# The three additions of each modulation step on GpSimd instead of VectorE

## The chip, the cores and the metric

The kernel runs on one core of a Trainium2 chip. The metric is the device time of one execution in microseconds (us); runs are compared by their median. The core's engines work side by side, each through its own list of instructions in order, and meet only at semaphores: TensorE (PE; its weight loads are PEld), VectorE (DVE), ScalarE (ACT), GpSimd (POOL), and SyncE (SP), which here issues most transfers. In the views a letter q behind an engine's name is its queue, where transfers are issued.

## The reference, cut to what matters

Two transformer blocks, one after the other, on 512 tokens of width 1024 in float32. The first ends with a gated feed-forward layer; the second begins with a vector of modulation:

```python
    hf = rms_norm(x, norm_ffn[l])
    gate, up = jnp.split(hf @ w_ffn_in[l], 2, axis=-1)          # 1024 x 5632
    x = x + (jax.nn.silu(gate) * up) @ w_ffn_out[l]             # 2816 x 1024
return rms_norm(x, norm_final)
...
def adaln(cond, w_mod, b_mod):                                  # w_mod: 1024 x 6144
    return jnp.split(jax.nn.silu(cond) @ w_mod + b_mod, N_MOD, axis=-1)
...
sh1, sc1, g1, sh2, sc2, g2 = adaln(c[:, None, :], p['w_mod'], p['b_mod'])
csh1, csc1, cg1, csh2, csc2, cg2 = adaln(c_ctx[None, None, :], p['w_mod'], p['b_mod'])
```

Of the second call only csh1 and csc1 are read later, a third of its columns. The modulation doesn't depend on the first block at all.

## The kernel before

**Layers and units.** Every layer with weights is cut into units that are numbered through the whole program and use two buffers in turn. For each unit SyncE loads the raw weights (w_raw), ScalarE rounds them to a high part (w_hi, L624), VectorE takes the rest as a low part (w_lo = w_raw - w_hi, L1071), and TensorE forms three products for each tile: high by high, high by low, low by high (L1678 to L1680). While TensorE works at one unit, ScalarE and VectorE split the weights of the next.

**The feed-forward passes.** The hidden width of 2816 is taken in two halves: up0 (11 units of 48 matmuls), down0 (8 units of 33), up1 (11), down1 (8). Behind an up unit VectorE scales gate and up out of PSUM (sg, af: L1454, L1455), ScalarE takes silu, VectorE multiplies (L1458), ScalarE rounds to a_hi, and VectorE subtracts to a_lo. Behind a down unit VectorE adds the result to xT (L1289, in down1 L1483). In down1 ScalarE then takes two squares of it (sq, sq_fin: L911, L912), which VectorE adds up (sqacc, sqacc_fin: L1487) for the norms that follow.

**The modulation beside them.** A vector times a matrix is done here without the weight buffers, in 32 steps, one beside each unit from the third of up0 to the fourth of down1. GpSimd loads w_mod in 24 chunks of 256 columns (1 MB each) into two buffers, mod_raw. The first eight chunks serve two steps, one for c and one for c_ctx; the others serve one. In a step

- ScalarE multiplies the chunk's eight rows of 128 by silu(c), one activation each, into mod_tmp, 128 x 8 x 256 (L751). There is one mod_tmp.
- VectorE adds the eight parts to one in three additions of 1024, 512 and 256 columns (L1244, L1246, L1250). The last writes mod_acc, which has two buffers.
- One unit later ScalarE rounds mod_acc to mod_high (L742), VectorE subtracts to mod_low (L1080), and TensorE sums both over the partitions with two matmuls against a matrix of -1 (L1750, L1751), the totals. They stand within the unit's own matmuls: after 42 of 48 in an up unit, after 27 of 33 in a down unit.
- Two units later VectorE takes the totals out of PSUM (L1235, L1239) into mod_cols.

The functions `mod_multiply` (ScalarE) and `mod_sum` (VectorE) are called once per unit with its name and number. `mod_step_in(name, i, lag)` gives the step that belongs to the unit, or to the one before it (lag 1) or two before it (lag 2). In both functions the part for lag 1 comes first and the step's own part last; ahead of them each engine splits the weights of the next unit, and behind them it takes up the results of this unit. ScalarE begins a step only when the step before it is added up (`act.wait_ge(mod_step, 3 * j)`). The names of units that carry a step are

```python
        MOD_STEPS = [(c, vec) for c in range(8) for vec in range(2)] + [(c, 0) for c in range(8, MOD_CHUNKS)]
        MOD_UNITS = [("up0", i) for i in range(2, FH)] + [("down0", i) for i in range(KT)] + \
            [("up1", i) for i in range(FH)] + [("down1", i) for i in range(6)]
```

so that steps 9 to 16 belong to down0 and steps 28 to 31 to down1. The fifth unit of down1 forms the vectors of the context and the sixth all others (`context_vectors`, `mod_vectors`).

GpSimd's list holds, in this order: the relative position table at the start, the 24 chunk loads (L2192), the spills of the queries (L2199), and, in the attention of the second block, the bias builds (L2208) and the scaling of scores (L2215).

Of the kernel before, what the change touches and what calls it, by code (L numbers as in the profile page):

```python
# [9 lines left out]
ALU = mybir.AluOpType  # L10
# [79 lines left out]
def at(x, n=1):  # L90
    return bass.ds(x, n)
# [24 lines left out]
def program(nc, t, consts, out):  # L116
# [4 lines left out]
    with ctx:  # L121
        base = 16512

        def place(name, off, shape, dt=F32):
            return nc.alloc_sbuf_tensor_at(name, shape, dt, offset=base + 4 * off)
# [93 lines left out]
        mod_tmp = place("mod_tmp", G + 8192, [P, KT, 256])  # L219
        mod_acc = [place(f"mod_acc{b}", G + 11776 + 256 * b, [P, 256]) for b in range(2)]  # L220


        MOD_CHUNKS = 24
        MOD_STEPS = [(c, vec) for c in range(8) for vec in range(2)] + [(c, 0) for c in range(8, MOD_CHUNKS)]
# [7 lines left out]
        def mod_step_in(name, i, lag=0):  # L232

            j = MOD_UNITS.index((name, i)) - lag if (name, i) in MOD_UNITS else -1
            return j if 0 <= j < len(MOD_STEPS) else None
# [58 lines left out]
        def bank(n, cols=512):  # L294
            return ps[:, n, 0:cols]

        def sem(name):
            return ctx.enter_context(nc.semaphore(name))
# [29 lines left out]
        silu_c_done, mod_mul, mod_step, mod_ps, mod_sb, mod_vec = (sem(n) for n in (  # L328
            "silu_c_done", "mod_mul", "mod_step", "mod_ps", "mod_sb", "mod_vec"))
        mod_in = [sem(f"mod_in{b}") for b in range(2)]  # L330
        mod_hi, mod_lo, mod_diag_done, mod_ext = sem("mod_hi"), sem("mod_lo"), sem("mod_diag_done"), sem("mod_ext")
# [733 lines left out]
        def _(dve):  # L1065
            v = nc.vector
# [12 lines left out]
            def low(out, full, high):  # L1079
                return v.tensor_tensor(out, full, high.bitcast(F32), ALU.subtract)  # L1080
# [39 lines left out]
            b, n, _, _ = tab["v"]  # L1120
# [7 lines left out]
            b, n, _, _ = tab["qk"]  # L1128
            for i in range(n):
                s = (b + i) % 2  # L1130
                next_split("qk", i, s, i == n - 1)
                for m in range(2):
                    j = 2 * i + m
# [15 lines left out]
            b, n, _, _ = tab["gates"]  # L1149
# [20 lines left out]
            b, n, _, _ = tab["conv_in"]  # L1170
            dve.wait_ge(cu_zero, 1)
            for i in range(n):
                s = (b + i) % 2
                next_split("conv_in", i, s, i == n - 1)
                c = cu[:, i % 2, :]
# [11 lines left out]
            b, n, _, _ = tab["conv_gate"]  # L1187
# [13 lines left out]
            b, n, _, _ = tab["branch"]  # L1201
            dve.wait_ge(sig_done, KT)
            for i in range(n):
# [5 lines left out]
                for m in range(2):  # L1209
                    j = 2 * i + m  # L1210
# [3 lines left out]
                for m in range(2):  # L1214
                    j = 2 * i + m
                    dve.wait_ge(br_step, j + 1)
                    v.tensor_tensor(mg[:, m, :], mg[:, m, :], mt[:, m, :], ALU.add).then_inc(mg_done, 1)
                for m in range(2):
                    j = 2 * i + m
# [4 lines left out]
            def mod_sum(name, i):  # L1224

                j = mod_step_in(name, i, 1)
                if j is not None:
                    dve.wait_ge(mod_hi, j + 1)
                    low(mod_low[j % 2][:, :], mod_acc[j % 2][:, :], mod_high[j % 2][:, :]).then_inc(mod_lo, 1)
                j = mod_step_in(name, i, 2)  # L1230
                if j is not None:
                    c, vec = MOD_STEPS[j]
                    o = 48 * vec + 2 * c
                    dve.wait_ge(mod_ps, j + 1)
                    v.scalar_tensor_tensor(mod_diag[:, :, :], bank(4 + j % 2, 256).rearrange("p (o n) -> p o n", o=2), -1.0,  # L1235
                                           ident.rearrange("p (o n) -> p o n", o=1).to_broadcast([P, 2, P]),
                                           ALU.mult, ALU.mult).then_inc(mod_diag_done, 1)
                    dve.wait_ge(mod_diag_done, j + 1)
                    v.tensor_reduce(mod_cols[:, o:o + 2], mod_diag[:, :, :], AX.X, ALU.add).then_inc(mod_ext, 1)  # L1239
                j = mod_step_in(name, i)  # L1240
                if j is None:
                    return
                dve.wait_ge(mod_mul, j + 1)
                v.tensor_tensor(mod_tmp[:, 0:4, :], mod_tmp[:, 0:4, :], mod_tmp[:, 4:8, :], ALU.add).then_inc(mod_step, 1)  # L1244
                dve.wait_ge(mod_step, 3 * j + 1)
                v.tensor_tensor(mod_tmp[:, 0:2, :], mod_tmp[:, 0:2, :], mod_tmp[:, 2:4, :], ALU.add).then_inc(mod_step, 1)  # L1246
                dve.wait_ge(mod_step, 3 * j + 2)
                if j >= 2:
                    dve.wait_ge(mod_ps, j - 1)
                v.tensor_tensor(mod_acc[j % 2][:, :], mod_tmp[:, 0, :], mod_tmp[:, 1, :], ALU.add).then_inc(mod_step, 1)  # L1250

            def context_vectors():

# [65 lines left out]
            b, n, _, _ = tab["mem_k"]  # L1319
            for i in range(n):  # L1320
# [8 lines left out]
                for m in range(2):  # L1329
                    j = 2 * i + m  # L1330
# [96 lines left out]
            for i in range(4):  # L1427
                dve.wait_ge(pe_done, o0 + i + 1)
                for m in range(2):
                    x = xT[:, 2 * i + m, :]  # L1430
# [40 lines left out]
            b, n, _, _ = tab["down1"]  # L1471
# [99 lines left out]
            b, n, _, _ = tab["na_qkv"]  # L1571
            for i in range(n):
# [37 lines left out]
                j = 2 * (i % 4)  # L1610
# [556 lines left out]
        @block.gpsimd  # L2167
        def _(pool):

            pool.memset(rpb_pad[:, :, :], 0.0).then_inc(rpb_zero, 1)  # L2170
            pool.wait_ge(rpb_zero, 1)
            pool.dma_start(rpb_pad[:, :, 17:48], t["l0_na_rpb_2"].rearrange("h a c -> (h a) c")
                           .rearrange("(p o) c -> p o c", o=2)).then_inc(rpb_in, 16)
            pool.dma_start(bass.AP(rpb_scr, TABLE, [[COPY + 1, 16], [1, 16]]), rpb_pad[0:16, 0, 0:16]).then_inc(rpb_copy, 16)
            pool.wait_ge(rpb_in, 16)
            scr = rpb_scr.ap()
            with pool.Fori(0, 16, 1) as c:
                pool.dma_start(scr[at(c * (COPY + 1), TABLE)].rearrange("(p n) -> p n", p=120),
                               rpb_pad[:, :, :].rearrange("p o c -> p (o c)")).then_inc(rpb_copy, 16)
            pool.wait_ge(rpb_copy, 16 * 17)  # L2180
            for row in range(GRID_H):
                pool.dma_start(bias_scr[row], bass.AP(rpb_scr, 16 + (7 - row) * 48, [[COPY, 16], [PITCH, NA_HEADS], [1, GRID_H * 48]])
                               ).then_inc(rpb_out, 16)

            w_mod = t["l0_w_mod_2"].rearrange("(k p) n -> p k n", p=P)
            pool.wait_ge(mo_lo, 2 * MEM_HEADS)
            for c in range(MOD_CHUNKS):
                if c >= 2:  # L2190
                    pool.wait_ge(mod_mul, sum(1 for x, _ in MOD_STEPS if x <= c - 2))
                pool.dma_start(mod_raw[c % 2][:, :, :], w_mod[:, :, 256 * c:256 * c + 256]).then_inc(mod_in[c % 2], 16)  # L2192


            b, n, _, _ = tab["na_qkv"]
            for j in range(4):
                pool.wait_ge(hn_lo, 4 + j + 1)
                for x, src in enumerate((q_hi, q_lo)):
                    pool.dma_start(q_scr[x, 256 * j:256 * j + 256, :].rearrange("(m p) n -> p m n", p=P),  # L2199
                                   src[:, 2 * j:2 * j + 2, :].bitcast(F32)).then_inc(q_spill if j < 3 else q_spill_last, 16)  # L2200

            def build_bias(head, kind):

                if kind == 0:
                    pool.wait_ge(gb_in[head % 2], 16 * (head // 2 + 1))
                w = cst[:, C_WIN + 32 * kind:C_WIN + 32 * kind + 32].rearrange("p (o j) -> p o j", o=1).to_broadcast([P, 8, 32])
                x0 = 16 - 8 * kind
                r = pool.tensor_tensor(bias[head % 2][:, kind, :].rearrange("p (i j) -> p i j", i=8), w, gb[head % 2][:, :, x0:x0 + 32],  # L2208
                                       ALU.subtract)
                if kind == 2:  # L2210
                    r.then_inc(bias_done, 1)

            def normalise(g):
                pool.wait_ge(ns_rden, g + 1)
                pool.tensor_tensor(sc[:, g % 4, :], sc[:, g % 4, :], na_rden[:, g % 4:g % 4 + 1].to_broadcast([P, 512]),  # L2215
                                   ALU.mult).then_inc(ns_norm, 1)

            pool.wait_ge(vc_ps, 4)
            for head in range(2):
                pool.memset(bias[head][:, 3, :], 0.0)  # L2220
                for kind in range(3):
                    build_bias(head, kind)
            normalise(0)
            normalise(1)
            for g in range(NA_G):
                if 1 < g + 1 < NA_G:
                    normalise(g + 1)
                head, tau = divmod(g, 4)
                if tau and head + 2 < NA_HEADS:
                    if tau == 1:  # L2230
                        pool.wait_ge(ns_max, 4 * head + 4)
                    build_bias(head + 2, tau - 1)
# [21 lines left out]
```

## Time and profile before

| | us |
|---|---|
| median of three runs | 1688.94 |
| lowest and highest | 1687.02, 1689.52 |
| profiled execution | 1689.44 |
| its span, first to last instruction | 1687.5 |
| TensorE busy | 1633.3 (97%) |
| VectorE busy | 980.0 (58%) |
| ScalarE busy | 768.1 (46%) |
| GpSimd busy | 143.1 (8%) |

Busy times are sums over the whole span, in which many stages follow one another; a matmul counts until its modelled end, so that two that overlap in the engine show longer than the spacing of their starts. What sets the pace is read from a single stage: from the idle time that its engines show, and from what ended it.

### The profile page before, as it was taken

The numbers are of one execution on the slowest core, as the hardware profiler recorded it, in microseconds if no ns is written. First come the engines' busy times: TensorE is split into PE (matmuls) and PEld (weight loads), VectorE is DVE, ScalarE is ACT, GpSimd is POOL, SyncE is SP. The second block draws the span as 40 slices with busy tenths as digits, with TensorE's granted clock in tenths as the row PEclk, the third lists the DMA queues.
The fourth block names the chain that finished last, engine by engine and source line by source line (L and its number), as shares of the span: only waits on it lengthen the run. The fifth ranks groups of instructions, "written<-read, shape, count | busy, mean of one in ns | idle before, by whom it ended". The sixth has DMA issues, their size and how long they took to land.

```text
span 1687.5 us, 22049 instructions
## 1 busy us (share of the span) xinstructions
PE 1633.3 (97%) x8706; PEld 1389.6 (82%) x8706; DVE 980.0 (58%) x1280; ACT 768.1 (46%) x1094; POOL 143.1 (8%) x177
## 2 busy tenths in 40 slices
PE   7999999999999999999999999989999899999998
PEld 6888888889898788888877888988887788888887
DVE  5345554566555577777777667437874655335543
ACT  4234433244444355655665378426772333223320
POOL 3000000000000000000000000127860000000000
PEclk8999999999999999999999999998999899999999
DMA  8321123324333254475553222499743132333332
GB/s 261 92 75 52 50 75 100 131 96 135 113 101 125 77 148 135 136 217 177 181 165 113 76 76 98 148 291 242 185 113 100 51 98 84 103 100 99 92 89 81
DMA packets 263750, 205.87 MB, mean 122 GB/s; under 512 B 7828, under 2 KB 249855, under 8 KB 263663
## 3 DMA queue, kind: packets, MB, share of 16 engines
q1 hardware_dynamic: 249518, 165.03, 33.4%
q0 software_dynamic: 9152, 33.28, 5.9%
q10 hardware_dynamic: 4992, 6.34, 1.3%
q8 instruction: 62, 1.02, 0.3%
q14 instruction: 26, 0.21, 0.0%
HBM read 187.10 MB, written 20.66 MB: 123 GB/s over the span
## 4 chain that ended last, share of the span: by engine, by line
PE 84%; DVE 6%; ACT 5%; DMA 2%; issue 1%; SPq 1%; POOL 1%; ACTq 0%; POOLq 0%; DVEq 0%
PE ps L1678 26%; PE ps L1680 25%; PE ps L1679 25%; DVE w_lo L1071 2%; ACT w_hi L624 2%; PE ps L2082 2%; PE ps L1811 1%; SPq L408 1%; POOL sc L2215 1%; ACT mod_tmp L751 1%; PE ps L2074 1%; PE ps L2075 1%; ACT np_hi L1032 1%; DVE np_lo L1080 0%; DVE q_lo L1523 0%
## 5 line engine op out<-in xcount | busy, mean ns | idle before, releaser
L1678 PE MATMUL ps<-h_hi,w_hi 128*128 128x512 f32 x960 | 376.3, 392 | 4.6 <-DVE h_lo L1499 2.5
L1679 PE MATMUL ps<-h_lo,w_hi 128*128 128x512 f32 x960 | 374.4, 390 | 0.0
L1680 PE MATMUL ps<-h_hi,w_lo 128*128 128x512 f32 x960 | 374.3, 390 | 0.0
L1071 DVE TENSOR_TENSOR w_lo<-w_raw,w_hi 128x2048 fp32r<-128x2048 f32 (+1 forms) x136 | 290.5, 2136 | 118.8 <-ACT w_hi L624 118.5
L624 ACT ACTIVATE w_hi<-w_raw 128x2048 fp32r<-128x2048 f32 (+1 forms) x136 | 242.3, 1782 | 118.6 <-PE ps L1680 113.6
L1678 PEld LDWEIGHTS ps<-h_hi,w_hi 128*128 128x128 f32 x960 | 180.6, 188 | 43.6 <-DVE w_lo L1071 3.2
L1680 PEld LDWEIGHTS ps<-h_hi,w_lo 128*128 128x128 f32 x960 | 180.5, 188 | 38.1
L1679 PEld LDWEIGHTS ps<-h_lo,w_hi 128*128 128x128 f32 x960 | 180.7, 188 | 36.3
L1678 PE MATMUL ps<-xg_hi,w_hi 128*128 128x512 f32 x352 | 137.5, 391 | 2.4 <-DVE w_lo L1071 2.4
L1680 PE MATMUL ps<-xg_hi,w_lo 128*128 128x512 f32 x352 | 137.2, 390 | 0.0
L1679 PE MATMUL ps<-a_lo,w_hi 128*128 128x512 f32 x352 | 137.1, 389 | 0.0
L1679 PE MATMUL ps<-xg_lo,w_hi 128*128 128x512 f32 x352 | 137.0, 389 | 0.0
L751 ACT ACTIVATE mod_tmp<-mod_raw,small 128x256 f32<-128x256 f32 x256 | 105.4, 495 | 0.0
L2192 POOL DMA_DIRECT2D mod_raw<-in_l_w_mod x24 | 21.3, 886 | 834.6 <-DVE h_lo L1080 494.7
L1678 PEld LDWEIGHTS ps<-xg_hi,w_hi 128*128 128x128 f32 x352 | 66.1, 188 | 15.7 <-DVE w_lo L1071 2.8
L1680 PEld LDWEIGHTS ps<-xg_hi,w_lo 128*128 128x128 f32 x352 | 66.1, 188 | 14.0
L1679 PEld LDWEIGHTS ps<-a_lo,w_hi 128*128 128x128 f32 x352 | 66.1, 188 | 13.2
L1679 PEld LDWEIGHTS ps<-xg_lo,w_hi 128*128 128x128 f32 x352 | 66.1, 188 | 13.0
L2215 POOL TENSOR_TENSOR sc<-sc,small 128x512 f32<-128x512 f32 x64 | 66.7, 1042 | 36.9 <-DVE small L1513 36.9
L1678 PE MATMUL ps<-an_hi,w_hi 128*128 128x512 f32 x176 | 68.7, 390 | 0.9 <-DVE w_lo L1071 0.9
L1678 PE MATMUL ps<-a_hi,w_hi 128*128 128x512 f32 x176 | 68.7, 390 | 0.0
L1680 PE MATMUL ps<-a_hi,w_lo 128*128 128x512 f32 x176 | 68.6, 390 | 0.0
(331 smaller groups left out, 3073.5 us busy)
## 6 DMA issues: line engine op xcount, KB each, us to landing
mod_raw<-in_l_w_mod POOLq DMA_DIRECT2D x24, 1024.0 KB, 7.4
w_raw<-in_w_ffn_in SPq DMA_DIRECT2D x44, 512.0 KB, 4.9
w_raw<-in_l_ffn_w_up SPq DMA_DIRECT2D x44, 512.0 KB, 4.5
w_raw<-in_w_in SPq DMA_DIRECT2D x40, 512.0 KB, 5.1
w_raw<-in_l_na_w_qkv SPq DMA_DIRECT2D x24, 512.0 KB, 4.5
w_raw<-in_w_mem_kv SPq DMA_DIRECT2D x16, 512.0 KB, 3.9
qd<-q_scr SPq DMA_DIRECT2D x32, 256.0 KB, 4.4
w_raw<-in_w_ffn_out SPq DMA_DIRECT2D x16, 384.0 KB, 3.7
```

The lines of the kernel that those rows point to most:

```text
L408: eng.dma_start(to[r], src[64 * r + span[tau]:64 * r + span[tau] + 32, 0:4, :].bitcast(F32)).then_inc(done, 16)
L624: act.activation(whi[s][:, 0:size], raw[s][:, 0:size], ACT.Copy).then_inc(w_hi, 1)
L751: last = act.activation(mod_tmp[:, k, :], mod_raw[c % 2][:, k, :], ACT.Copy, scale=silu_c[:, 8 * vec + k:8 * vec + k + 1])
L1032: act.activation(np_hi[:, g % 2, :], bank(prob_bank(g)), ACT.Copy).then_inc(np_h, 1)
L1071: v.tensor_tensor(wlo[s][:, 0:size], raw[s][:, 0:size], whi[s][:, 0:size].bitcast(F32), ALU.subtract).then_inc(w_lo, 1)
L1678: mm(o, w_h, x_h, start=first, stop=False, **kw)
L1679: mm(o, w_h, x_l, start=False, stop=False, **kw)
L1680: return mm(o, w_l, x_h, start=False, stop=last, **kw)
L1811: last = mm(z[:, zat[n] + (j - n) * P:zat[n] + zlen[n]], w, s[:, zat[j]:zat[j] + zlen[j]], start=False, stop=j == TT - 1, skip_group_check ...
L2082: last = nc.tensor.transpose(bank(prob_bank(g))[:, c * P:c * P + P], sc[:, g % 4, c * P:c * P + P], ident)
L2192: pool.dma_start(mod_raw[c % 2][:, :, :], w_mod[:, :, 256 * c:256 * c + 256]).then_inc(mod_in[c % 2], 16)
L2215: pool.tensor_tensor(sc[:, g % 4, :], sc[:, g % 4, :], na_rden[:, g % 4:g % 4 + 1].to_broadcast([P, 512]), ALU.mult).then_inc(ns_norm, 1)
```

## The change

The three additions of a step move from VectorE's list to GpSimd's, with their waits. GpSimd's loop, which ran over the chunks and only loaded them, now runs over the steps: it waits for the step's multiplication, issues the load of the chunk after the next where this step was the last to read its buffer, and then adds. Loads 2 to 23 are issued behind the same multiplications as before. On VectorE the reader of mod_diag gets a wait of its own for the reduction of the step before.

```diff
@@ mod_sum, VectorE
                     dve.wait_ge(mod_ps, j + 1)
+                    if j:
+                        dve.wait_ge(mod_ext, j)
                     v.scalar_tensor_tensor(mod_diag[:, :, :], ...
...
-                j = mod_step_in(name, i)
-                if j is None:
-                    return
-                dve.wait_ge(mod_mul, j + 1)
-                v.tensor_tensor(mod_tmp[:, 0:4, :], mod_tmp[:, 0:4, :], mod_tmp[:, 4:8, :], ALU.add).then_inc(mod_step, 1)
-                dve.wait_ge(mod_step, 3 * j + 1)
-                v.tensor_tensor(mod_tmp[:, 0:2, :], mod_tmp[:, 0:2, :], mod_tmp[:, 2:4, :], ALU.add).then_inc(mod_step, 1)
-                dve.wait_ge(mod_step, 3 * j + 2)
-                if j >= 2:
-                    dve.wait_ge(mod_ps, j - 1)
-                v.tensor_tensor(mod_acc[j % 2][:, :], mod_tmp[:, 0, :], mod_tmp[:, 1, :], ALU.add).then_inc(mod_step, 1)
...
@@ GpSimd
-            for c in range(MOD_CHUNKS):
-                if c >= 2:
-                    pool.wait_ge(mod_mul, sum(1 for x, _ in MOD_STEPS if x <= c - 2))
+
+            def load_chunk(c):
+
                 pool.dma_start(mod_raw[c % 2][:, :, :], w_mod[:, :, 256 * c:256 * c + 256]).then_inc(mod_in[c % 2], 16)
+            load_chunk(0)
+            load_chunk(1)
+            for j, (c, vec) in enumerate(MOD_STEPS):
+                pool.wait_ge(mod_mul, j + 1)
+                if (vec == 1 or c >= 8) and c + 2 < MOD_CHUNKS:
+                    load_chunk(c + 2)
+                pool.tensor_tensor(mod_tmp[:, 0:4, :], mod_tmp[:, 0:4, :], mod_tmp[:, 4:8, :], ALU.add).then_inc(mod_step, 1)
+                pool.wait_ge(mod_step, 3 * j + 1)
+                pool.tensor_tensor(mod_tmp[:, 0:2, :], mod_tmp[:, 0:2, :], mod_tmp[:, 2:4, :], ALU.add).then_inc(mod_step, 1)
+                pool.wait_ge(mod_step, 3 * j + 2)
+                if j >= 2:
+                    pool.wait_ge(mod_ps, j - 1)
+                pool.tensor_tensor(mod_acc[j % 2][:, :], mod_tmp[:, 0, :], mod_tmp[:, 1, :], ALU.add).then_inc(mod_step, 1)
```

## Rows read from the trace of the kernel before

**Rows 1.** Tile mod_tmp, all: durations ns min/median/max, first and last start us

```profile
L751 ACT ACTIVATE mod_tmp<-mod_raw,small x256: 492/494/502, 586.5 to 903.2; 128x256 f32<-128x256 f32 x128
L1244 DVE TENSOR_TENSOR mod_tmp<-mod_tmp x32: 1224/1226/1227, 589.8 to 903.7; 128x1024 f32<-128x1024 f32 x32
L1246 DVE TENSOR_TENSOR mod_tmp<-mod_tmp x32: 691/692/694, 591.0 to 905.0; 128x512 f32<-128x512 f32 x32
L1250 DVE TENSOR_TENSOR mod_acc<-mod_tmp x32: 424/425/428, 591.8 to 905.7; 128x256 f32<-128x256 f32 x32
```

**Rows 2.** The table by stage: down0, then the first units of down1

```profile
core 0: us, PE busy (x) PEld busy (x) DVE busy (x) ACT busy (x) POOL busy (x), PEclk, DMA share, GB/s
...
685.50:752.00 66.50, 66.40 (x300) 54.84 (x299) 51.82 (x71) 44.84 (x90) 5.28 (x6) 1.00 0.61 187
...
872.00:910.00 38.00, 33.25 (x147) 26.32 (x145) 29.02 (x42) 25.30 (x50) 1.77 (x2) 1.00 0.42 132
```

**Rows 3.** The chain of waits, in down1: start us, us, what

```profile
882.31 3.21 ACT mod_tmp L751 x8
...
887.87 0.69 DVE xT L1483
...
889.83 1.27 ACT w_hi L624
891.40 3.21 ACT mod_tmp L751 x8
```

**Rows 4.** Timeline of TensorE, the totals of steps 9, 15, 16, 28: start, us

```profile
696.49 0.28 PE L1750 MATMUL ps<-mod_high,cstr 128*128 128x256 f32 x1
...
742.97 0.28 PE L1750 MATMUL ps<-mod_high,cstr 128*128 128x256 f32 x1
...
754.12 0.28 PE L1750 MATMUL ps<-mod_high,cstr 128*128 128x256 f32 x1
...
884.06 0.39 PE L1750 MATMUL ps<-mod_high,cstr 128*128 128x256 f32 x1 [1.07 <-DVE mod_low L1080]
```

**Rows 5.** Groups of GpSimd by shape: busy us, mean ns, idle before

```profile
L2215 POOL TENSOR_TENSOR sc<-sc,small 128x512 f32<-128x512 f32 x64 | 66.7, 1042 | 36.9 <-DVE small L1513 36.9
L2208 POOL TENSOR_TENSOR bias<-cst,gb 128x256 f32<-128x256 f32 x48 | 37.2, 778 | 0.7 <-DMA gb<-bias_scr 0.7
```

**Rows 6.** Timelines of GpSimd and VectorE, attention stage; all w_lo splits

```profile
1120.48 0.74 POOL L2208 TENSOR_TENSOR bias<-cst,gb 128x256 f32<-128x256 f32 x1 [0.68 <-DMA gb<-bias_scr]
...
1121.47 2.59 DVE L1071 TENSOR_TENSOR w_lo<-w_raw,w_hi 128x2048 fp32r<-128x2048 f32 x1 [1.12 <-ACT w_hi L624]
...
1121.87 2.78 POOL L2208 TENSOR_TENSOR bias<-cst,gb 128x256 f32<-128x256 f32 x1
...
L1071 DVE TENSOR_TENSOR w_lo<-w_raw,w_hi x136: 1618/2292/2587, 15.3 to 1664.3; 128x2048 fp32r<-128x2048 f32 x104, 128x1408 fp32r<-128x1408 f32 x32
```

**Rows 7.** Timeline of GpSimd: start us, us, instruction, idle before and its releaser

```profile
1.55 0.92 POOL L2172 DMA_DIRECT2D rpb_pad<-in_l_na_rpb  x1 [0.49 <-POOL rpb_pad L2170]
...
690.35 0.88 POOL L2192 DMA_DIRECT2D mod_raw<-in_l_w_mod  x1 [20.88 <-ACT mod_tmp L751]
...
1049.51 0.72 POOL L2199 DMA_DIRECT2D q_scr<-q_hi  x1 [162.82 <-DVE q_lo L1080]
```

**Rows 8.** Timelines of ScalarE and VectorE around the steps

```profile
686.46 0.40 ACT L742 ACTIVATE mod_high<-mod_acc 128x256 fp32r<-128x256 f32 x1
686.76 3.30 ACT L751 ACTIVATE mod_tmp<-mod_raw,small 128x256 f32<-128x256 f32 x8
...
694.55 0.42 DVE L1080 TENSOR_TENSOR mod_low<-mod_acc,mod_high 128x256 fp32r<-128x256 f32 x1
...
849.94 3.29 ACT L751 ACTIVATE mod_tmp<-mod_raw,small 128x256 f32<-128x256 f32 x8
...
860.25 0.40 ACT L742 ACTIVATE mod_high<-mod_acc 128x256 fp32r<-128x256 f32 x1
```

## The prediction

> **What bounds the kernel now.** I read the table by stage first, then the chain of waits, then the timelines engine by engine. The modulation's multiplications run from 586.5 to 903.2 us [rows 1]. In down0 (685.5 to 752) TensorE is busy for 66.40 of 66.50 us [rows 2]: there it sets the pace, and VectorE's additions are hidden under matmuls. From 872 to 910 us, the first units of down1, it is busy for 33.25 of 38.00 us. The reader should see 4.75 us missing there, and in the chain of waits who holds it up: multiplication on ScalarE, additions and xT update on VectorE, squares and w_hi split on ScalarE, next multiplication, 9.09 us round (891.40 - 882.31) [rows 3]. TensorE shows the same wait, 1.07 us before the totals at 884.06 [rows 4].
>
> TensorE's own pace comes from the totals' starts: six periods from 696.49 to 742.97 are 46.48 us, 7.75 us for a down unit. The first totals of up1 follow 11.15 us later, at 754.12; an up unit is longer [rows 4]. So down0 runs at TensorE's 7.75 us, an up layer at about 11.1, and down1 at 9.09 instead of 7.75.
>
> **The change, part by part.**
>
> *Removed from VectorE.* Per step 1.226 + 0.692 + 0.425 = 2.34 us, 32 times: 75.0 us [rows 1]. In up0, down0 and up1 this is worth nothing, since TensorE never waits for it. In down1 the xT update no longer stands behind the additions. Were nothing put in their place, four rounds could shrink from 9.09 to 7.75 us: 5.4 us at most. The 4.75 us of idle say about the same.
>
> *Added to GpSimd.* Three additions of 128x1024, 128x512 and 128x256. GpSimd's own rows are 1042 ns for a 128x512 product and 778 ns on average for a 128x256 subtraction, 0.74 us for a single one [rows 5, 6]. Lower bound: the line through 0.74 and 1.04 gives 1.64 for 1024 columns, sum 1.64 + 1.04 + 0.74 = 3.42 us. Upper bound: the 256-column price in proportion, 0.74 x 7 = 5.2 us. I take the 512-column price in proportion for the first two, and 0.65 (between 0.52 and 0.74) for the last: 2.08 + 1.04 + 0.65 = 3.77 us, since 512 columns is the nearest in size to the two that weigh most. Against VectorE's 2.34 us this is 1.4 us more per step. The Trainium skill (GPSIMD Engine Reference, section 3.1) gives 4497 ns for an addition of 2048 columns; an estimate from it in proportion is 3.93 us, by which the result would be about 1 us later; no run here shows such an addition.
>
> *Waits of GpSimd for itself.* Two inside each step. The nearest row is a transfer behind a fill, 0.49 us [rows 7], but a transfer also shows 0.30 behind ScalarE (690.35 against a multiplication ended at 690.06 [rows 8]), so about 0.19 of it is the wait. VectorE's own is about 0.03. I take 0.15 each, 0.30 per step, with bounds 0.03 and 0.30 each.
>
> *Moved.* The chunk load now stands ahead of the additions on GpSimd: 0.30 us to wake, 0.88 us to issue [rows 7]. The other 22 loads keep their trigger, so transfers start no earlier. Behind a blocked GpSimd stand only additions and later loads; the spills of the queries come 163 us after the last load [rows 7]. The new wait for mod_ext on VectorE is for a reduction done one unit before: nothing. The wait for mod_ps that moves with the last addition is for totals two steps back: nothing either.
>
> **The new ring.** mod_tmp has one buffer, so step j + 1 multiplies only after step j is added up, and mod_high stands ahead of it on ScalarE. Multiplication 3.29 [rows 8], wake 0.10, additions 3.77, their waits 0.30, wake of ScalarE 0.06, mod_high 0.30 (686.46 to 686.76 [rows 8]): 7.82 us without a load; with one, 0.30 + 0.88 - 0.10 more: 8.90 us. Before, it was 3.29 + 0.04 + 2.40 + 0.04 + 0.30 = 6.07. TensorE's 7.75 us covers 6.07 and covers neither of the new ones. The wakes of 0.10 and 0.06 are estimates from starts in the same timelines; each is worth under 1 us in all.
>
> **Who is in the way.** One place of the trace has GpSimd reading two SBUF tensors while VectorE subtracts two of them. The w_lo split starts at 1121.47 inside a bias build and takes 2.59 us instead of 2.29, the only one of its size that is longer; the next bias build starts at 1121.87 and takes 2.78 us instead of 0.74, ending 0.59 us after w_lo [rows 6]. So VectorE lost 0.30 us and GpSimd 2.04 us: whoever came second waited for the other to finish. It is a single event, but both sides fit. The Trainium skill says so as a rule (SBUF - State Buffer, Who interferes with whom): a VectorE instruction with two SBUF inputs and a GpSimd one that reads SBUF exclude each other, the second waiting in full. By this rule, the trace agrees, with 2.59 and 2.78 us; if they shared instead, the result would be the first rival below.
>
> In down0 it strikes at each step. Split and multiplication alternate on ScalarE; when the ring is late, w_hi (1.27 us [rows 3]) follows straight behind the multiplication, and w_lo is ready some 1.4 us after its end. The first addition then runs: to 2.2 us after, or with a load from 1.2 to 3.3. So w_lo goes in behind it, and the second addition waits for w_lo: 1.63 us, less 0.25 that the row above shows as overlap, less the 0.15 in which GpSimd would have stood anyway: 1.2 us per step.
>
> **down0.** The multiplication of step 9 ends at 686.76 + 3.30 = 690.06 as before [rows 8]. With its load: 690.06 + 1.18 + 3.77 + 0.30 + 1.2 + 0.06 = 696.58 for mod_high, then 0.44, mod_low's wake and 0.42: totals at 697.5 instead of 696.49, 1.0 us late. Before, mod_low was done at 694.97 [rows 8], so 1.5 us of slack is spent. Then six rings to step 15, three with loads: 6 x (7.82 + 1.2) + 3 x 1.08 = 57.4, plus 0.66 because the last w_lo is of 2048 columns: 58.1 us against 46.48. Sum: 1.0 + 11.6 = 12.6 us lost.
>
> **up0 and up1.** At a late up1 step the multiplication ends at 853.23 and mod_high starts at 860.25: 7.02 us [rows 8]. Needed with a load: 0.30 + 0.88 + 3.77 + 0.30 + 0.06 = 5.31 us. The 1.7 us over cover a collision or two with VectorE's af and a_lo, subtractions and products of 128x512 that cost what the 128x512 addition does, 0.69 [rows 1]. I take nothing; at most 2 us.
>
> **down1.** VectorE's path is freed, but the ring takes over: 8.90 (steps 28 and 29 load), 7.82 (30, 31), and the two sqacc sums go in between additions, 0.69 - 0.25 - 0.15 = 0.3 us each: 9.5, 9.5, 8.4, 8.4 against 9.09, which is -0.5 us. Then mod_low stands behind a late w_lo once, 1 us of its 1.63. I take +0.5, with bounds of -5.4 (nothing in the way) and +5 (the upper waits, and w_lo between additions at each step).
>
> **Sum.** 12.6 + 0 + 0.5 = 13 us. The profiled execution took 1689.44 us (span 1687.5 and 1.9 around it); 1702.5 after. The median of the runs is 0.5 us lower, so 1702 us, 0.8% slower.
>
> **Rivals.** No change can be told from the measurement within 0.2%, 3.4 us.
>
> *GpSimd and VectorE share.* The long bias build could have another cause, being one of GpSimd's first; against it, w_lo lost 0.30 us as well. Without the 1.2 us: step 9 in time with 0.2 to spare, then 6 x 7.82 + 3 x 1.08 - 46.48 = 3.7, less 0.2: +3.5 in down0. In down1 -0.2 x 2 - 1.3 x 2 = -3.0. Result 1689 us, between 1685 and 1694: no change.
>
> *Faster: quick additions, no exclusion.* With the lower bound (3.42, waits of 0.03) the ring is 7.23 without and 8.31 with a load, 7.8 on average: down0 stays at TensorE's pace. Place of the gain: down1, where xT goes at once, -0.8 x 2 - 1.35 x 2 = -4.3: 1685 us, at most 1683.5. It decides where additions and waits together stay under 7.75 - 3.75 = 4.0 us with nothing between them. For it: GpSimd's 128x512 row is just 1.04; against it: the load's 1.08 and the collision row.
>
> *Dear additions.* By 5.2 us, 1.4 more per step: down0 9.8 more, up1's ring 8.90 + 1.2 + 1.4 = 11.5 against 11.15, some 4 us over eleven units, down1 5 more: 1721 us. Or a cost at each change between transfer and addition, such as the 0.68 us idle before GpSimd's first tensor instruction at 1120.48 [rows 6]: 6 loaded steps on the path, 4 us: 1706. For it: 256 columns cost 0.74; against it: 512 cost 1.04.
>
> **Chances.** Forecast 0.70, sharing 0.13, quick additions 0.07, dear additions 0.10. The range reaches from 1690, which leaves out quick additions and about half of sharing (0.13), to 1709, which leaves out the upper part of dear additions (0.07). The forecast's own: 1697 (additions of 3.42) to 1708 (down1 at +5). Slower by over 0.2%: 0.70 + 0.10 + 0.01 of sharing = 0.81. Within: 0.10. Faster: 0.07 + 0.02 = 0.09.
>
> **What would show it.** In the profile after: three GpSimd rows of 32, about 2.1, 1.0 and 0.65 us bare, the second longer in down0; w_lo rows with maxima 1 us or more over 1.63 and 2.29; totals in down0 8.9 to 10.3 us apart instead of 7.75, with TensorE idle before them; up1 at 11.15 still; down1 near 9. The last totals of down0 about 12.6 us later. Wrong if the additions on GpSimd overlap w_lo at full speed (then 1689), if their sum is under 3.4 or over 4.5 us, or if down1 turns to 7.75.

## The result, and the profile after

The changed kernel took 1711.95 us (median of 4 runs, 1711.20 to 1712.77), the kernel before on the same chip 1689.23 us (4 runs, 1687.02 to 1692.14): a ratio of 1.0134, 95% interval 1.0116 to 1.0151. It is slower, as forecast, but by 22.7 us instead of 13, and 1711.95 lies above the range of 1690 to 1709. The profiled execution has a span of 1711.0 us, 23.5 more than before.

The tile mod_tmp after the change, with the columns of [rows 1]:

```profile
L751 ACT ACTIVATE mod_tmp<-mod_raw,small x256: 490/494/504, 586.9 to 926.4; 128x256 f32<-128x256 f32 x128
L2190 POOL TENSOR_TENSOR mod_tmp<-mod_tmp x32: 2375/2412/2428, 590.3 to 926.9; 128x1024 f32<-128x1024 f32 x32
L2192 POOL TENSOR_TENSOR mod_tmp<-mod_tmp x32: 1277/1624/3219, 592.7 to 929.4; 128x512 f32<-128x512 f32 x32
L2196 POOL TENSOR_TENSOR mod_acc<-mod_tmp x32: 721/1066/1077, 594.1 to 931.1; 128x256 f32<-128x256 f32 x32
```

The minima are the additions with nothing in their way. The first is always near 2.41 us; the second and third have medians far above their minima, 1.62 over 1.28 and 1.07 over 0.72. That spread is VectorE.

One round of down0 in the timelines of GpSimd, VectorE, ScalarE and TensorE (start us, us):

```profile
699.75 3.29 ACT L751 ACTIVATE mod_tmp<-mod_raw,small 128x256 f32<-128x256 f32 x8
703.12 2.40 POOL L2190 TENSOR_TENSOR mod_tmp<-mod_tmp 128x1024 f32<-128x1024 f32 x1 [3.73 <-ACT mod_tmp L751]
704.35 2.65 DVE L1071 TENSOR_TENSOR w_lo<-w_raw,w_hi 128x1408 fp32r<-128x1408 f32 x1 [1.38 <-ACT w_hi L624]
705.60 2.56 POOL L2192 TENSOR_TENSOR mod_tmp<-mod_tmp 128x512 f32<-128x512 f32 x1
708.23 0.72 POOL L2196 TENSOR_TENSOR mod_acc<-mod_tmp 128x256 f32<-128x256 f32 x1
708.99 0.42 ACT L742 ACTIVATE mod_high<-mod_acc 128x256 fp32r<-128x256 f32 x1 [4.67 <-POOL mod_acc L2196]
709.91 0.39 PE L1741 MATMUL ps<-mod_high,cstr 128*128 128x256 f32 x1 [1.55 <-DVE mod_low L1080]
```

w_lo starts inside the first addition and takes 2.65 us instead of 1.62; the second addition starts inside w_lo and takes 2.56 us instead of 1.28, ending 1.16 us after it. From one multiplication to the next (699.75 to 709.31, behind mod_high) are 9.56 us. TensorE waits 1.55 us at the end. Its totals in down0, from those of step 9 to those of step 15, are 9.55 us apart without a load and 10.68 with one, where [rows 4] had 7.75; the last round is 11.35:

```profile
700.36 0.39 PE L1741 MATMUL ps<-mod_high,cstr 128*128 128x256 f32 x1 [1.46 <-DVE mod_low L1080]
...
720.60 0.39 PE L1741 MATMUL ps<-mod_high,cstr 128*128 128x256 f32 x1 [2.66 <-DVE mod_low L1080]
...
730.16 0.38 PE L1741 MATMUL ps<-mod_high,cstr 128*128 128x256 f32 x1 [1.53 <-DVE mod_low L1080]
...
761.75 0.39 PE L1741 MATMUL ps<-mod_high,cstr 128*128 128x256 f32 x1 [3.33 <-DVE mod_low L1080]
```

VectorE's groups by shape (busy us, mean ns, idle before) show what it lost to GpSimd:

```profile
L1071 DVE TENSOR_TENSOR w_lo<-w_raw,w_hi 128x1408 fp32r<-128x1408 f32 x32 | 63.1, 1972 | 21.0 <-ACT w_hi L624 21.0
...
L1449 DVE TENSOR_TENSOR af<-af,sg 128x512 f32<-128x512 f32 x22 | 25.9, 1177 | 3.8 <-ACT sg L894 3.8
```

Before, the same two groups had means of 1626 and 693 ns. VectorE was relieved of 75 us and is busy only 40.5 us less (939.5 instead of 980.0): about 35 us of what it shows as busy is waiting inside an instruction.

The table by stage has a second thing, in the column PEclk, the granted clock of TensorE. Four of the stretches of 4 us in which it is below 1.00:

```profile
584.00:588.00 4.00, 4.00 (x15) 3.19 (x14) 2.19 (x3) 3.45 (x5) 0.00 (x0) 0.78 0.89 252
...
764.00:768.00 4.00, 4.00 (x13) 3.11 (x13) 2.35 (x2) 2.23 (x3) 3.25 (x2) 0.67 0.37 116
896.00:900.00 4.00, 3.79 (x11) 3.10 (x12) 1.41 (x4) 1.61 (x5) 2.08 (x2) 0.57 0.72 193
916.00:920.00 4.00, 3.94 (x12) 3.16 (x13) 1.45 (x4) 2.27 (x6) 2.09 (x1) 0.60 0.63 178
```

These hold times in which TensorE ran partly at 1.2 GHz instead of 2.4: 11 to 15 matmuls in 4 us where 19 or 20 fit, and matmul records of 0.63 us beside 0.39. Before each it had been idle for 2.36, 3.33, 2.13 and 2.11 us. Such a dip can cost about 1.7 us: with the one at 764 the first unit of up1 takes 12.88 us (761.75 to 774.63), where [rows 4] had 11.15. Whether it costs that much depends on whether TensorE would have been busy all the time; the experiments show places where it would not. From 580 to 976 us the kernel before had one dip (at 946), the changed one five (these four, and one at 969, which lies as far behind the last totals as the one at 946 does before).

So the 23.5 us of the profiled execution come from these places, by the starts of the totals in both timelines: 1.9 ahead of down0 (the dip at 584), 16.8 in down0 (682.59 to 761.75 against 680.65 to 742.97), 1.7 in the first unit of up1 (the dip at 764), nothing in the rest of up1 (ten units 11.16 us apart), 2.1 in down1 (886.18 to 934.05 against 865.59 to 911.34), with two dips in it, and 0.8 behind it.

### The profile page after: what moved, and what is told of

It is laid out like the page before. It is cut to its first block, busy times and chain, and to the rows that moved or that the text cites. A ratio compares the mean times of both kernels' runs of the same rounds, so it can differ in the third digit from the quotient of the medians.

```text
span 1711.0 us, 22080 instructions
## 1 busy us (share of the span) xinstructions
PE 1641.7 (96%) x8706; PEld 1393.8 (81%) x8706; DVE 939.5 (55%) x1184; ACT 768.5 (45%) x1094; POOL 304.4 (18%) x273
## 4 chain that ended last, share of the span: by engine, by line
PE 80%; DVE 6%; ACT 5%; POOL 3%; issue 2%; DMA 2%; SPq 2%; ACTq 0%; POOLq 0%; DVEq 0%
PE ps L1669 25%; PE ps L1671 24%; PE ps L1670 24%; DVE w_lo L1071 2%; SPq L408 1%; PE ps L2073 1%; PE ps L1802 1%; ACT w_hi L624 1%; ACT mod_tmp L751 1%; POOL mod_tmp L2192 1%; POOL mod_tmp L2190 1%; POOL sc L2219 1%; DMA v_scr<-vo_hi 1%; ACT np_hi L1032 0%; DVE np_lo L1080 0%
## 5 line engine op out<-in xcount | busy, mean ns | idle before, releaser
L1071 DVE TENSOR_TENSOR w_lo<-w_raw,w_hi 128x2048 fp32r<-128x2048 f32 (+1 forms) x136 | 305.1, 2244 | 120.5 <-ACT w_hi L624 120.2
L2190 POOL TENSOR_TENSOR mod_tmp<-mod_tmp 128x1024 f32<-128x1024 f32 x32 | 77.0, 2408 | 102.7 <-ACT mod_tmp L751 102.4
```

Of the source, the lines that this page charges most:

```text
L1071: v.tensor_tensor(wlo[s][:, 0:size], raw[s][:, 0:size], whi[s][:, 0:size].bitcast(F32), ALU.subtract).then_inc(w_lo, 1)
L2190: pool.tensor_tensor(mod_tmp[:, 0:4, :], mod_tmp[:, 0:4, :], mod_tmp[:, 4:8, :], ALU.add).then_inc(mod_step, 1)
```

## The experiments

Most of them alter one part of the changed kernel; the last three look for a version that beats both. Ratios are to the kernel before, run on the same chip.

**The additions on VectorE in down0 alone, on GpSimd everywhere else.**

```diff
@@ GpSimd, behind the load
+                if 9 <= j <= 16:
+                    continue
@@ mod_sum, VectorE
+                if j is None or not 9 <= j <= 16:
+                    return
+                dve.wait_ge(mod_mul, j + 1)
...
```

> The additions of steps 9 to 16 (those of down0) are taken by VectorE again, the other 24 steps stay on GpSimd. Theory: only in down0 is the ring longer than TensorE's unit. Totals of down0 7.75 us apart, the 16.8 us lost there and the 1.7 us of half clock at the start of up1 come back, down1 stays as in the changed kernel: 1692 to 1696 us. Rival: collisions with VectorE and the price of additions are paid in up0, up1 and down1 as well: above 1700.

Measured 1691.05 us (10 runs), ratio 1.0006, interval 0.9996 to 1.0015, just under the expected 1692 to 1696. Taking back eight of 32 steps removes the loss as far as the times can tell. Its totals in down0 are 7.75 us apart, and from 576 to 976 us its clock shows no dip.

In down1 the additions stand on GpSimd as in the changed kernel, so the two runs show what the two dips there are worth. TensorE's totals of steps 26 and 31, here:

```profile
865.35 0.28 PE L1752 MATMUL ps<-mod_high,cstr 128*128 128x256 f32 x1
...
913.09 0.38 PE L1752 MATMUL ps<-mod_high,cstr 128*128 128x256 f32 x1 [0.97 <-DVE mod_low L1080]
```

and in the changed kernel:

```profile
886.18 0.28 PE L1741 MATMUL ps<-mod_high,cstr 128*128 128x256 f32 x1
...
934.05 0.39 PE L1741 MATMUL ps<-mod_high,cstr 128*128 128x256 f32 x1 [0.62 <-DVE mod_low L1080]
```

That is 47.74 us without a dip and 47.87 with two; the kernel before takes 45.75. TensorE waits 1.0 to 2.1 us ahead of the totals of each of these rounds even without a dip, so that what the lower clock takes can come out of such waits. The 2 us lost in down1 are thus those of the additions, and the dips there cost next to nothing.

**The additions on GpSimd in down0 alone.** The complement: the two conditions reversed.

> GpSimd takes the additions of down0 alone (steps 9 to 16); everything else is on VectorE as before the change. Theory (the ring of down0 carries the loss, down1 and the up stages carry none of it but dips to half clock behind idle gaps of PE): down0 longer by 16 to 17.5 us, one dip of some 1.7 us behind its end, total 1705 to 1709. Rival (a good part of the loss comes from the stages around it): total below 1702.

1708.42 us (4 runs), ratio 1.0108, interval 1.0084 to 1.0132. down0 takes 79.16 us from the totals of step 7 to those of step 15 (680.16 to 759.32), as in the changed kernel to the hundredth. The dip behind down0, though, did not come, after the same idle time:

```profile
759.32 0.38 PE L1752 MATMUL ps<-mod_high,cstr 128*128 128x256 f32 x1 [3.33 <-DVE mod_low L1080]
```

```profile
760.00:764.00 4.00, 4.00 (x20) 3.28 (x19) 0.90 (x3) 3.81 (x7) 1.69 (x2) 1.00 0.41 103
764.00:768.00 4.00, 4.00 (x19) 3.34 (x18) 3.77 (x1) 0.00 (x0) 3.92 (x2) 1.00 0.77 257
```

The first is TensorE's timeline, the second the table by stage. So the theory on the ring held, and its word on the dip did not: an idle stretch of 3.33 us is followed by a dip in one execution and not in another.

The time was lost nearly all the same. The third totals behind down0 come 35.01 us after its last (759.32 to 794.33) instead of 33.44, as TensorE waits for mod_low:

```profile
783.08 0.38 PE L1752 MATMUL ps<-mod_high,cstr 128*128 128x256 f32 x1 [0.95 <-DVE mod_low L1080]
```

The code of up1 is that of the kernel before here, which has no such wait; what is new is how late down0 leaves ScalarE and VectorE. So the 1.7 us at the start of up1 in the changed kernel can't simply be put down to the clock: there mod_low of step 17 was ready at 785.71, only 0.06 us ahead of its totals, in spite of the dip. What full clock would have saved there is not shown.

**The load behind the additions.**

```diff
                 pool.wait_ge(mod_mul, j + 1)
-                if (vec == 1 or c >= 8) and c + 2 < MOD_CHUNKS:
-                    load_chunk(c + 2)
                 pool.tensor_tensor(mod_tmp[:, 0:4, :], ...)
...
+                if (vec == 1 or c >= 8) and c + 2 < MOD_CHUNKS:
+                    load_chunk(c + 2)
```

> The chunk load is issued behind the step's three additions instead of ahead of them; nothing else changes. Theory: the ring through the one mod_tmp (multiplication, GpSimd, mod_high, next multiplication) sets down0's pace, and a load lengthens a ring by 1.13 us (10.69 against 9.55 us between totals). Issued behind the additions it falls into GpSimd's wait for the next multiplication (3.7 us): all rings of down0 at 9.55 us, four loaded steps by 1.13 = 4.5 us less, and 1 to 2 us in down1: 1705.5 to 1707.5 us. Rival: the additions and their collisions alone set the pace and the issue of a load hides: within 2 us of 1712.

1701.67 us (4 runs), ratio 1.0069, interval 1.0050 to 1.0088, 4 us under the theory's range. The rounds to the totals of steps 10 to 14 are now all about 9.55 us, with a load or without, and down0 takes 74.3 us (681.51 to 755.82), 4.9 less than in the changed kernel: the load on GpSimd's path costs what the theory said. The profiled execution is 10.5 us shorter (1700.5 against 1711.0): another 2.9 us come from down1 (44.97 from the totals of step 26 to those of step 31, against 47.87), where 1 to 2 were expected; the rest lies where the edit changes little, 1.1 ahead of down0 and 1.6 behind down1. From 576 to 976 us this execution has one dip (at 757) where the changed kernel had five.

**Fills in the place of the additions.** Five fills of GpSimd (2048, 768, 1536, 512 and 256 columns) write mod_tmp and mod_acc and read nothing, so the sums are left out; together they are longer than the additions (4.79 us against 4.41).

```diff
-                pool.tensor_tensor(mod_tmp[:, 0:4, :], mod_tmp[:, 0:4, :], mod_tmp[:, 4:8, :], ALU.add)
+                pool.memset(mod_tmp[:, :, :], 0.0)
...
+                pool.memset(mod_acc[j % 2][:, :], 0.0)
```

> The additions are left out: in their place GpSimd fills the same tiles with zeros, in fills that together last about as long (2.45, 1.33 and 0.8 us bare against 2.40, 1.28 and 0.73) and write SBUF but read nothing. Theory: VectorE's subtractions with two SBUF inputs and GpSimd's additions exclude each other, 1.28 us per step of down0. Without reads w_lo is back at 1.63 us, the second fill at its bare length, the rings at about 8.5 and 9.6 us, 1.1 us less for each of 7 in down0 and 2 to 3 us in down1: 1701 to 1704 us. Rival: no exclusion, the length of GpSimd's work carries it all: rings of 9.55 and 10.69 us, w_lo over 2.6 us as before, 1711 to 1714.

1698.74 us (4 runs), ratio 1.0045, interval 1.0029 to 1.0062: under both ranges, on the side of exclusion. GpSimd's and VectorE's timelines in the same round:

```profile
699.51 1.82 POOL L2190 MEMSET mod_tmp<- 128x2048 f32 x1 [3.71 <-ACT mod_tmp L751]
701.39 0.74 POOL L2192 MEMSET mod_tmp<- 128x768 f32 x1
702.19 1.39 POOL L2194 MEMSET mod_tmp<- 128x1536 f32 x1
703.63 0.53 POOL L2198 MEMSET mod_tmp<- 128x512 f32 x1
704.22 0.31 POOL L2200 MEMSET mod_acc<- 128x256 f32 x1
```

```profile
700.75 1.62 DVE L1071 TENSOR_TENSOR w_lo<-w_raw,w_hi 128x1408 fp32r<-128x1408 f32 x1 [1.37 <-ACT w_hi L624]
```

w_lo runs through three fills and takes its bare 1.62 us, and no fill is longer than its like elsewhere. The round is 8.72 us (mod_high at 695.84 and 704.56) although GpSimd has 0.38 us more work of its own. What made the second addition wait 1.28 us is that both engines read.

**A column in the place of the second operand.** Each addition adds one column of 128 values, repeated, in place of the other half of the products, so the sums are not formed.

```diff
-                pool.tensor_tensor(mod_tmp[:, 0:4, :], mod_tmp[:, 0:4, :], mod_tmp[:, 4:8, :], ALU.add)
+                pool.tensor_tensor(mod_tmp[:, 0:4, :].rearrange("p k n -> p (k n)"),
+                                   mod_tmp[:, 0:4, :].rearrange("p k n -> p (k n)"),
+                                   silu_c[:, 0:1].to_broadcast([P, 1024]), ALU.add)
...
```

> The second operand of each addition is one column of a small tile, repeated, instead of a second row of mod_tmp, so the eight parts are not added up; sizes and waits stay. Theory: the 128x512 row at 1.04 us, from which the additions were priced at 3.77 us, was cheap because one of its operands was such a column; two full operands cost 2.2 ns a column. With the column the additions take about 1.9, 1.04 and 0.6 us, rings 0.85 us shorter, 6 us less in down0 and 1 to 2 in down1: 1703 to 1706. Rival: the price does not depend on the operand: 2.40, 1.28 and 0.73 us again, 1710 to 1714.

1700.03 us (4 runs), ratio 1.0060, interval 1.0043 to 1.0076: 3 us under the theory's range and 10 under the rival's. The tile mod_tmp, with the columns of [rows 1]:

```profile
L2190 POOL TENSOR_TENSOR mod_tmp<-mod_tmp,small x32: 1889/1912/1917, 589.4 to 915.1; 128x1024 f32<-128x1024 f32 x32
L2192 POOL TENSOR_TENSOR mod_tmp<-mod_tmp,small x32: 1034/1042/2975, 591.4 to 917.0; 128x512 f32<-128x512 f32 x32
L2196 POOL TENSOR_TENSOR mod_acc<-mod_tmp,small x32: 612/615/1117, 592.5 to 918.5; 128x256 f32<-128x256 f32 x32
```

512 columns against a repeated column cost 1.04 us here, exactly GpSimd's own row of before [rows 5], which also has a repeated column (small) as its second operand. Two full operands cost 1.28. With additions of 1.90 + 1.04 + 0.61 = 3.55 us bare, near the 3.77 of the forecast, the time is near the forecast as well, and down0 takes 72.9 us (680.24 to 753.13), 10.6 more than before, with one dip in it.

**Two product buffers.** Odd steps multiply into a second buffer, and ScalarE multiplies step j ahead of mod_high of step j - 1, so that the ring through mod_tmp is cut; the additions stay on GpSimd.

```diff
@@ mod_multiply, ScalarE
-                if j:
-                    act.wait_ge(mod_step, 3 * j)
+                if j >= 2:
+                    act.wait_ge(mod_step, 3 * j - 3)
                 for k in range(KT):
-                    last = act.activation(mod_tmp[:, k, :], ...)
+                    last = act.activation(mod_halves(j)[k // 4][:, k % 4, :], ...)
...
```

> GpSimd keeps all the additions, but the products of odd steps go to a second buffer, and ScalarE multiplies step j before it splits the total of step j-1. Theory (the time went into the ring through the single product buffer): the down0 rounds fall from 9.55 and 10.7 us to about 7.75, PE stays full there, total 1684 to 1691. Rival (VectorE is held up by GpSimd whatever the ring, and its own w_lo is what comes late): down0 rounds stay above 8.6, total above 1697. A count of dips to half clock that stays at 5 would add some 5 us to either.

1708.32 us (4 runs), ratio 1.0110, interval 1.0091 to 1.0130. The theory fails; the rival has the total, but neither its rounds nor its w_lo. In down0 four rounds are back at 7.9 us, beside others of 9.2 to 10.1; down0 takes 69.7 us (686.33 to 756.07), 7.4 more than before instead of 16.8, one dip of the clock among them. What holds the long rounds is a VectorE instruction that had not met GpSimd until then, in VectorE's timeline:

```profile
703.72 2.40 DVE L1090 TENSOR_TENSOR mod_low<-mod_acc,mod_high 128x256 fp32r<-128x256 f32 x1 [1.72 <-ACT mod_high L763]
```

and in GpSimd's:

```profile
703.46 2.38 POOL L2201 TENSOR_TENSOR mod_tmp<-mod_tmp 128x1024 f32<-128x1024 f32 x1 [0.86 <-ACT mod_tmp L757]
```

With the new order GpSimd starts its longest addition just before mod_low, which takes 2.40 us instead of 0.42, directly ahead of TensorE's totals. The same costs 5.2 us in up0 (83.2 us from 603.09 to 686.33, where seven units of 11.15 make 78.0), and down1 is 6.6 us longer, two dips among them. Cutting the ring took 9.4 us back in down0; the exclusion, met at another place, gave most of it away again. The buffer and the order were changed together; a second buffer in the old order was not tried.

**The changed kernel again.**

> The changed kernel unchanged, another execution. If the four extra dips to half clock (at 582, 764, 897, 917 us) belong to this kernel's idle gaps, they come again at the same places and the total is 1711 to 1713. If they fall by chance, one or more is missing and the total is up to 5 us lower.

1709.23 us (4 runs), ratio 1.0124, interval 1.0107 to 1.0142. The dips came again near 762, 895 and 915; the one at 584 is missing, after the same 2.36 us of idle time, which the kernel before has there too (582.08). So three of the four came at the same places in both profiles, and one came by chance. Over the timed runs, (1 - clock) x span is 22.6 us on average for its four and 16.6 for the 13 of the kernel before. These 6 us of lower clock are not time lost one for one: of the four, the run at 0.985 took 1709.16 us and one at 0.989 took 1711.07.

**Additions on VectorE, in down1 behind the update of xT.** This one starts from the kernel before.

```diff
@@ mod_sum, VectorE
+                if name != "down1":
+                    mod_add(name, i)
+
+            def mod_add(name, i):
+
                 j = mod_step_in(name, i)
...
@@ down1, VectorE
                 v.tensor_tensor(xT[:, i, :], xT[:, i, :], bank(2 * ((b + i) % 2)), ALU.add).then_inc(evac, 1)
+                mod_add("down1", i)
```

> Additions on VectorE as before the change, but in down1 placed behind the update of xT instead of ahead of it. Theory (in down1 of the kernel before, the additions ahead of the update set the round of 9.09 us): rounds near 7.8 to 8.3, total 1683 to 1687. Rival (down1 is held by another chain, the multiplications of the next step behind the additions): rounds stay at 8.9 to 9.1, total 1688 to 1691.

1686.54 us (10 runs), ratio 0.9982, interval 0.9969 to 0.9996. VectorE's timeline of a round, then two of TensorE's totals:

```profile
884.36 0.69 DVE L1488 TENSOR_TENSOR xT<-xT,ps 128x512 f32<-128x512 f32 x1 [1.19 <-PE ps L1686]
884.96 1.22 DVE L1249 TENSOR_TENSOR mod_tmp<-mod_tmp 128x1024 f32<-128x1024 f32 x1
...
888.68 1.62 DVE L1071 TENSOR_TENSOR w_lo<-w_raw,w_hi 128x1408 fp32r<-128x1408 f32 x1
```

```profile
882.44 0.38 PE L1756 MATMUL ps<-mod_high,cstr 128*128 128x256 f32 x1 [0.23 <-DVE mod_low L1080]
...
890.69 0.39 PE L1756 MATMUL ps<-mod_high,cstr 128*128 128x256 f32 x1 [0.25 <-DVE mod_low L1080]
```

xT no longer stands behind the additions, which now run while ScalarE takes the squares. The rounds are 8.25 us instead of 9.09 [rows 3], and TensorE waits 0.25 us instead of 1.07 [rows 4].

**GpSimd in the two up stages only,** VectorE in down0 and, placed as in the last run, in down1: `if 9 <= j <= 16 or j >= 28` in both places.

> GpSimd keeps the additions in the two up stages alone (steps 0 to 8 and 17 to 27); down0 is on VectorE as before the change, and down1 too, there behind the update of xT. Theory (in the up stages the additions are covered by PE, which is full there, so neither the relief of VectorE nor its hold-ups move the time): the same as the run with the additions of down1 alone placed behind, 1683 to 1689, rounds of down0 at 7.75 and of down1 near 8.05. Rival (the relief in the up stages brings something, or the hold-ups there cost something): more than 3 us away from that run on either side.

1688.57 us (10 runs), ratio 0.9993, interval 0.9981 to 1.0004: 1.9 us from the last run by the two ratios, as the theory said. Relieving VectorE where TensorE is full is worth nothing; nor do the hold-ups there cost anything that can be told.

**The better version, timed again.**

> The version with the additions of down1 on VectorE behind the update of xT, timed again in more rounds. If its gain is the four down1 rounds that fell from 9.09 to 8.03 us (4.3 us, less what a dip to half clock more or fewer hides), the ratio is 0.997 to 0.9985 and its interval lies below 1. If the first interval was luck, the ratio is 0.9995 or more.

1686.24 us (12 runs, 1684.55 to 1690.04), ratio 0.9976, interval 0.9965 to 0.9987. The expectation reads the rounds as 8.03 us; by the timeline above they are 8.25, so its 4.3 us should be four times 0.84, 3.4 us. The ratio is 4.0 us and agrees with either. This version beats the kernel before and the changed one, with the additions left on VectorE.

## Why the prediction was wrong

**What bounds the kernel: right.** down0 had no room, the up stages had, and down1's pace was set by ScalarE and VectorE. The last was shown by moving the additions behind xT: 9.09 to 8.25 us a round.

**The ring: right in kind, one term too small.** The step that failed is "2.08 + 1.04 + 0.65 = 3.77 us". The bare additions measured 2.41 + 1.28 + 0.72 = 4.41 us. The row chosen for its nearness in size, 1042 ns for 128x512 [rows 5], has a repeated column as its second operand; the other row, 0.74 for 128x256 [rows 6], has none (L2208 subtracts a full tile from 32 values that are repeated eight times), and the 256-column addition, with two full operands, measured 0.72. The choice should have gone by the kind of operands, not by size, and not in proportion either: that made 5.2 us of the row of 0.74. The three measured prices lie on a line of 0.16 us plus 2.20 ns per column ((2.41 - 0.72) / 768). The run with repeated columns shows both: the old row's price, and a time near the forecast. The Trainium skill's figure for 2048 columns (GPSIMD Engine Reference, section 3.1), 4497 ns, agrees with this line to 4% (0.16 + 2.20 x 2.048 = 4.67 us, an estimate); taken in proportion it gave 3.93, too little, mostly because that leaves out the fixed part of each instruction.

The 0.64 us count at seven rounds: 4.5 us. The waits of GpSimd for itself were dearer in the forecast than in the trace (0.15 each; 703.12 + 2.40 to 705.60 is 0.08), which gives 1 us back. Collision and load came 0.08 and 0.05 us dearer each time, 0.8 us in all. In sum down0 lost 16.8 us instead of 12.6. (The 58.1 us of the forecast add up to 58.0; nothing hangs on it.) These 4.2 us alone would have left the result inside the range, near 1706.

**The exclusion: right.** 1.2 us per step was forecast, 1.28 came (2.56 against 1.28 bare). Fills, which read nothing, leave w_lo at 1.62 us and take no harm themselves. The Trainium skill has this (SBUF — State Buffer, Who interferes with whom): a VectorE instruction with two SBUF inputs contends with a GpSimd instruction that reads SBUF, not with one that only writes it; the trace agrees, with these 1.62 us beside 2.65. The measurement rules out the rival by which the two share.

**The load: right.** 1.08 us per loaded round forecast, 1.13 measured (10.68 against 9.55); the run with the load behind the additions took it out.

**up0 and up1: right but for the start of up1.** Nothing was taken, at most 2 us. The other units of up1 keep their 11.15 us, and the run with GpSimd in the up stages alone loses nothing that can be told. But the first unit of up1 lost 1.7 us, with the dip at 764, and with GpSimd in down0 alone up1 lost 1.57 us without one. The forecast let the late ring of down0 end with down0.

**down1: within its bounds, and too small by the same price.** +0.5 us was forecast, 2.1 came, and 2.0 in the run with down0 on VectorE, which has no dip there. The 0.64 us of the additions, less the 0.14 of the waits, stand in each of the four rings of down1: 2.0 us, by which the forecast would have been +2.5 (an estimate).

**What was not in the sum at all: the clock.** The forecast held TensorE's 7.75 and 11.15 us for constants. The first profile has four dips more than the kernel before, the second three. They cost less than their number says. The one at 584 stands in the 1.9 us ahead of down0 and came by chance. The one at 764 stands in the 1.7 us at the start of up1, of which the full clock would have saved an unknown part. The two in down1 cost 0.1 us at most (47.87 against 47.74). What decides in which executions a dip follows stays open: 3.33 us of idle time were followed by one in both profiles of the changed kernel and not when down0 alone was on GpSimd; 2.36 us at 582 were followed by one in the first of the two and not in the second, nor in the kernel before; three stretches of 1.8 to 2.1 us in down1 were not, when down0 was on VectorE; and the dip at 946 of the kernel before has none over 0.5 us in the 10 us ahead of it. That the extra dips come from the idle time is therefore only argued, from their places. The Trainium skill (TensorE: Matmul & The Clock Gate, Part 1) says that the clock follows how busy the engine has lately been, by a measure that runs free of the program's start; by this rule the same gap can be followed by a dip in one execution and not in the next, as here, but no run shows the measure itself. It was not tried to fill the gaps with other matmuls.

By places, 4.2 us in down0, 1.6 in down1, 1.7 at the start of up1 and 1.9 ahead of down0 make 9.4 of the 10.4 us between the forecast (12.6 + 0.5) and the first profile (23.5). The rest, mostly the 0.8 us behind down1, is less than the runs of either kernel scatter. The second measurement, whose profile lacks the dip at 584, lies 20.7 us above the kernel before (1709.23 against 1688.53), so some 2 us of the miss may be chance.

## What to carry to other kernels

Price an operation by a row with the same kinds of operands, also where another row is nearer in size, and allow for a fixed part in each instruction. Charge a stretch at the lower clock only where TensorE would have had no idle time. Before work moves to GpSimd, look for the loop with a single buffer that it will sit in, and for every VectorE instruction with two SBUF inputs that can fall into it: cutting the loop only moved the collision to the next such instruction. And where an addition is in the way of a stage, try first to place it behind the instruction that others wait for, on the engine where it is cheap: here that was the whole gain.

## What the runs showed of the hardware that was not expected

- GpSimd's additions with a repeated column as second operand take 1.90, 1.04 and 0.61 us for 1024, 512 and 256 columns, with two full operands 2.41, 1.28 and 0.72.
- GpSimd's fills and VectorE's subtractions do not disturb each other (w_lo 1.62 us across three fills), its additions do fully: mod_low of 0.42 us took 2.40 behind an addition of 2.38. An instruction of VectorE with one input in PSUM (L1446) kept its 0.68 us inside an addition of 2.43 (788.28 in the changed kernel).
- Idle stretches of TensorE of 2 to 3.3 us were followed, in some executions and not in others, by stretches of 4 us with a granted clock of 0.57 to 0.78, with matmul records of 0.63 us beside 0.39. In down1, where TensorE waits for other engines, two of them cost 0.1 us (47.87 against 47.74); the one at the start of up1 stands in a loss of 1.7 us.
